# Which engine rounds the operand of two shifted norms, in a two-block Trainium2 kernel

### Which function is being tuned?

```python
def rmsnorm(x, g):
    xf = x.astype(jnp.float32)
    y = xf * lax.rsqrt(jnp.mean(xf * xf, axis=-1, keepdims=True) + EPS)
    return (y * g.astype(jnp.float32)).astype(x.dtype)

def modulate(h, shift, scale):
    return h * (1.0 + scale[:, None, :]) + shift[:, None, :]

def second_block(x, c, ...):            # x: 1 x 256 x 2048
    c_act = jax.nn.silu(c)
    for layer in range(2):
        if layer == 1:
            h_kv = modulate(rmsnorm(x, kv_norm_g), kv_shift, kv_scale)      # norm "x3", first result
            shared = nsa_shared_kv(h_kv, w_kv, ...)
        h = modulate(rmsnorm(x, norm_g[layer]), shift, scale)               # layer 0: norm "x2"; layer 1: "x3", second result
        out = s5_mixer(h, ...) if layer == 0 else nsa_mixer(h, ..., *shared)
        x = x + gate[:, None, :] * out
    return rmsnorm(x, final_norm_g)
```

### Which lines change?

In the norms with a shift ScalarE writes the whole value (not rounded) of the two tiles to where the low part will be. VectorE then makes the high part out of it, for both tiles in one operation of 128x512 from SBUF to SBUF, and subtracts as before. In the x3 norm ScalarE writes one of the two tiles of the second result, and VectorE the other, out of PSUM, between its rounding and its subtraction; it waits for ScalarE to be through with the bank first. The later ScalarE copy that rounds the second result waits for VectorE's step.

```diff
--- before.py
+++ after.py
@@ -585,6 +585,7 @@
         act_ready, trig_done, s5_ready = sem("c_act_ready"), sem("trig_done"), sem("s5_ready")
         act_steps, dve_steps, pool_steps = sem("act_steps"), sem("dve_steps"), sem("pool_steps")
         ang_ready, rope_ready = sem("ang_ready"), sem("rope_ready")
+        hn_whole = sem("hn_whole")
         mod_gain, gate_kept, gate_landed = sem("mod_gain"), sem("gate_kept"), sem("gate_landed")
         ssm_landed = [sem(f"ssm_in{b}_landed") for b in range(3)]
         ssm_prepared, ssm_u_ready = (sem("ssm_" + n) for n in ("prep", "u"))
@@ -1276,6 +1277,7 @@
 
             def local(step):
                 if step[0] == "hn":
+                    act.wait_ge(*read(SIDE[("norm", "x3", 2 * step[1] + 1)]))
                     part = slice(4 * step[1], 4 * step[1] + 4)
                     act.activation(r32(hnT[0][:, part, :]), hnT[1][:, part, :], ACT.Copy).then_inc(hn_hi, 1)
                 elif step[0] == "swap":
@@ -1506,13 +1508,17 @@
                     for c in range(2):
                         k = 2 * j + c
                         part = side_bank(n)[:, c * S:(c + 1) * S]
-                        ins = act.activation(r32(dst[0][:, k, :]), part, ACT.Identity, scale=gain[:, k:k + 1],
-                                             bias=0.0 if shift is None else shift[:, k:k + 1])
-                        if tag == "x3":
-
-                            gain2, shift2 = gains[:, 2, k:k + 1], modv[:, PIECES.index("nsa_shift"), k:k + 1]
-                            ins = act.activation(hnT[1][:, k, :], part, ACT.Identity, scale=gain2, bias=shift2)
+                        if shift is None:
+                            ins = act.activation(r32(dst[0][:, k, :]), part, ACT.Identity, scale=gain[:, k:k + 1], bias=0.0)
+                        else:
+                            ins = act.activation(dst[1][:, k, :], part, ACT.Identity, scale=gain[:, k:k + 1],
+                                                 bias=shift[:, k:k + 1])
                     ins.then_inc(rounded, 1)
+                    if tag == "x3":
+
+                        k = 2 * j
+                        act.activation(hnT[1][:, k, :], side_bank(n)[:, 0:S], ACT.Identity, scale=gains[:, 2, k:k + 1],
+                                       bias=modv[:, PIECES.index("nsa_shift"), k:k + 1]).then_inc(hn_whole, 1)
                 elif kind == "idx":
                     h = step[1]
                     act.wait_ge(*written(n))
@@ -1950,18 +1956,24 @@
                     tag, j = step[1:]
                     dst, gain, shift = NORM_TO[tag]
                     dve.wait_ge(rounded, ROUNDED[step] + 1)
-                    for c in range(2):
-                        k = 2 * j + c
-                        part, hi_k, lo_k = side_bank(n)[:, c * S:(c + 1) * S], dst[0][:, k, :], dst[1][:, k, :]
-                        if shift is None:
+                    if shift is None:
+                        for c in range(2):
+                            k = 2 * j + c
+                            part, hi_k, lo_k = side_bank(n)[:, c * S:(c + 1) * S], dst[0][:, k, :], dst[1][:, k, :]
                             ins = dve.scalar_tensor_tensor(out=r32(lo_k), in0=part, scalar=gain[:, k:k + 1], in1=as32(hi_k),
                                                            op0=ALU.mult, op1=ALU.subtract)
-                        else:
-                            did(dve.tensor_scalar(lo_k, part, gain[:, k:k + 1], shift[:, k:k + 1], ALU.mult, ALU.add))
-                    if shift is not None:
-                        did.wait()
-                        ins = dve.tensor_tensor(r32(both(dst[1], j)), both(dst[1], j), as32(both(dst[0], j)), ALU.subtract)
-                    ins.then_inc(done, 1)
+                        ins.then_inc(done, 1)
+                        return
+                    top_part, whole = both(dst[0], j), both(dst[1], j)
+                    did(dve.tensor_scalar(r32(top_part), whole, 1.0, None, ALU.mult))
+                    if tag == "x3":
+
+                        k = 2 * j + 1
+                        dve.wait_ge(hn_whole, j + 1)
+                        did(dve.tensor_scalar(hnT[1][:, k, :], side_bank(n)[:, S:2 * S], gains[:, 2, k:k + 1],
+                                              modv[:, PIECES.index("nsa_shift"), k:k + 1], ALU.mult, ALU.add))
+                    did.wait()
+                    dve.tensor_tensor(r32(whole), whole, as32(top_part), ALU.subtract).then_inc(done, 1)
                 elif kind == "turn_act":
                     dve.wait_ge(rounded, ROUNDED[step] + 1)
                     top_part, low_part = (act_tiles(x, step[1]) for x in actT)
```

### What does the profiler show before the change?

One profiled execution on the slowest core, in us unless ns is written; L12 is line 12 of the kernel. 1 busy time (PEld: TensorE's weight loads), 2 busy tenths in 40 slices (PEclk: granted clock), 3 DMA queues, 4 the chain that ended last, 5 costly groups with the idle time before them and its releaser, 6 DMA issues.

```text
span 3116.6 us, 47882 instructions
## 1 busy us (share of the span) xinstructions
PE 3049.4 (98%) x17388; PEld 2597.7 (83%) x17388; DVE 2186.7 (70%) x2859; ACT 1502.0 (48%) x2033; POOL 253.4 (8%) x322
## 2 busy tenths in 40 slices
PE   7999999999999998999999999899999999999998
PEld 7888888888888887888888888799998788888887
DVE  6778887667767766776756765899865657566675
ACT  6455444554444444444444444666544533455653
POOL 0000000015555520000000000000000000000000
PEclk9999999999999999999999999999999999999999
DMA  6677776658888875998879985455455478644445
GB/s 244 214 247 245 252 278 220 198 191 303 312 285 306 316 252 165 285 280 250 295 253 269 273 259 195 136 170 170 156 184 187 161 250 295 217 153 144 163 169 189
DMA packets 268328, 711.49 MB, mean 228 GB/s; under 512 B 26848, under 2 KB 119264, under 8 KB 266592
## 3 DMA queue, kind: packets, MB, share of 16 engines
q1 hardware_dynamic: 251328, 669.07, 64.5%
q10 hardware_dynamic: 10912, 24.96, 2.4%
q0 software_dynamic: 5888, 14.69, 1.3%
HBM read 696.03 MB, written 12.60 MB: 227 GB/s over the span
## 4 chain that ended last, share of the span: by engine, by line
PE 72%; POOL 7%; DMA 7%; DVE 3%; ACT 2%; issue 1%; ACTq 0%; DVEq 0%; SPq 0%; POOLq 0%
PE psum L819 45%; PE psum L800 9%; PE psum L781 7%; DMA ssm_kept<-work 3%; PE psum L783 3%; DMA work<-in_ssm_bc 3%; POOL work L2502 2%; POOL work L2486 1%; POOL work L2504 1%; POOL work L2492 1%; POOL work L2505 1%; PE psum L906 1%; DMA ring<-in_stream 1%; PE psum L833 1%; DVE ring_parts L2222 1%
## 5 line engine op out<-in xcount | busy, mean ns | idle before, releaser
L2222 DVE TENSOR_TENSOR ring_parts<-ring,hi_parts 128x1024 fp32r<-128x1024 f32 x1002 | 1209.3, 1238 | 438.5 <-ACT hi_parts L1341 433.1
L1341 ACT ACTIVATE hi_parts<-ring 128x1024 fp32r<-128x1024 f32 x1002 | 1029.0, 1058 | 754.7 <-DMA ring<-in_stream 729.4
L819 PE MATMUL psum<-hi_parts,arena_low_parts 128*128 128x512 f32 x3472 | 1109.5, 391 | 1.6 <-DVE ring_parts L2222 1.3
L819 PEld LDWEIGHTS psum<-hi_parts,arena_low_parts 128*128 128x128 f32 x3472 | 652.1, 188 | 139.8 <-issue 2.8
L819 PE MATMUL psum<-ring_parts,arena_low_parts 128*128 128x512 f32 x1888 | 734.9, 389 | 0.0
L819 PE MATMUL psum<-hi_parts,arena_high_parts 128*128 128x512 f32 x2224 | 730.9, 394 | 1.1 <-DVE arena_high_parts L1977 1.1
L819 PEld LDWEIGHTS psum<-hi_parts,arena_high_parts 128*128 128x128 f32 x2224 | 417.5, 188 | 91.2 <-issue 4.7
L819 PEld LDWEIGHTS psum<-ring_parts,arena_low_parts 128*128 128x128 f32 x1888 | 354.9, 188 | 72.1
L819 PE MATMUL psum<-ring_parts,arena_high_parts 128*128 128x512 f32 x960 | 373.7, 389 | 0.0
L781 PE MATMUL psum<-arena_low_parts,hi_parts 128*128 128x512 f32 x1024 | 367.7, 403 | 5.3 <-DVE arena_low_parts L1963 3.8
L783 PE MATMUL psum<-arena_low_parts,ring_parts 128*128 128x256 f32 x960 | 270.0, 281 | 0.0
(11 more groups left out here) (380 smaller groups left out, 2676.5 us busy)
## 6 DMA issues: line engine op xcount, KB each, us to landing
ring<-in_stream SPq DMA_DIRECT2D x1272, 512.0 KB, 4.5
ssm_kept<-work POOLq DMA_DIRECT2D x16, 512.0 KB, 7.2
arena_high<-ssm_kept ACTq DMA_DIRECT2D x11, 512.0 KB, 3.3
work<-ssm_kept ACTq DMA_DIRECT2D x5, 512.0 KB, 3.3
arena_high<-in_mem ACTq DMA_DIRECT2D x2, 1024.0 KB, 6.0
arena_high<-in_x ACTq DMA_DIRECT2D x1, 2048.0 KB, 12.3
a_wide<-early ACTq DMA_DIRECT2D x1, 2048.0 KB, 17.3
work<-in_ssm_bc POOLq DMA_DIRECT2D x64, 32.0 KB, 4.3
```

Of the source, the lines that this page charges most:

```text
L819: mm = pe.matmul(stream_bank(b + t), r32(x[part][:, kg * KG + kk, t * P:(t + 1) * P]), r32(cols), start=(kg == 0 and kk == 0 and n == 0), ...
L1341: act.activation(r32(hi[:, g % RING, cols]), ring[:, g % RING, cols], ACT.Copy).then_inc(hi_made, 1)
L2222: dve.tensor_tensor(r32(slot), slot, as32(hi[:, g % RING, cols]), ALU.subtract).then_inc(cut_done, 1)
```

### How long did it take before?

| what | value |
|---|---|
| median of three runs | 3120.73 us |
| profiled execution, its own time | 3118.39 us |
| span of its profile | 3116.6 us |
| TensorE (PE) busy | 3049.4 us, 98% |
| VectorE (DVE) busy | 2186.7 us, 70% |
| ScalarE (ACT) busy | 1502.0 us, 48% |
| mean granted TensorE clock | 0.993 |

### What was predicted before the run?

TensorE bounds the whole program, 98% busy, but waits for VectorE's subtraction in the last steps of both shifted norms. Gains of 0.8 us (x2) and 2.0 us (x3) sum to 2.8 us, giving 3118.0 us, range 3114.5 to 3121.5 us.

### What happened to the run time?

About level: a run takes 0.14% less time than it did.

| what | before | after |
|---|---|---|
| median | 3120.84 us (22 runs, 3116.11 to 3127.75) | 3115.56 us (22 runs, 3113.41 to 3118.62) |
| ratio of after to before, 95% interval | | 0.9986, [0.998, 0.9992] |
| profiled execution, its own time | 3118.39 us | 3113.41 us |
| span of its profile | 3116.6 us | 3111.6 us |

The kernel became faster by 0.14%, which is 4.4 us (0.0014 x 3120.84), with an interval of 2.5 to 6.2 us. The medians as they stand differ by 5.3 us; where the text says 4.4 us it goes by the ratio. The forecast was 2.8 us and 3118.0 us.

A forecast was written before the change was run, and what follows sets the result against it.

The forecast's parts named there:

- main term: x3 norm: first step 0.8 us sooner, seven steps at 0.17 us less; 2.0 us of the 2.8 us.
- 0.8 us for x2: x2 norm: eight steps end some 3 us sooner, of which 0.8 us is counted as arriving.
- VectorE sets the pace of x2: x2 norm: VectorE's step of 1.63 us falls to about 1.2 us with one SBUF operation replacing two out of PSUM.
- the two reasons: x2 norm, why only 0.8 us arrives: ScalarE waited for TensorE's transposes; its work behind the norm holds up the first chunk.
- ScalarE sets the pace of x3, VectorE does afterwards: x3 norm: four ScalarE operations, 1.8 us a step, become three, 1.35 us; VectorE then bounds at about 1.65 us.
- x3 term: x3 norm: 0.8 us from the first step and 1.2 us from seven more; all 2.0 us arrive.
- The slower side: x3 norm: added PSUM operation waits, VectorE's step exceeds 2 us, weight splits start later; about 3127 us, chance of slower 0.04.

### Why was the prediction right in direction and inside its range, and short in its main term?

**The main cause.** The kernel gained 4.4 us (ratio 0.9986, 0.998 to 0.9992), and the larger part of it, about 3 us, because each of the eight steps of the x3 norm, ahead of the sparse attention's keys and values, fell from 1.82 to 1.52 us and the first was ready 0.9 to 1.1 us sooner. The stretch from the norm's first transpose to its last subtraction went from 17.65 to 14.41 us, and TensorE waits for it. With the change made in x3 alone the kernel was 4.4 us faster too (1.6 to 7.2); with it made in x2 alone it was level (2.8 us to either side). The forecast was 2.8 us, from 0.8 us for x2 and 2.0 us for x3. Its range, 3114.5 to 3121.5 us, also held the time before, so that it held the result is weak evidence for the terms; they are judged below by the traces.

**VectorE sets the pace of x2, and its shortening mostly does not arrive: right, but one of the two reasons was wrong.** The forecast said that eight steps of x2 end 3 us sooner and 0.8 us of it arrive. The stretch from the first transpose to the last subtraction shortened by more, 4.56 us (16.88 to 12.32): a step came to 1.07 us and not 1.2 us, and the first subtraction, which the forecast left out, ended 0.58 us sooner. What arrived at a fixed matmul behind the norm was 1.17 us in the whole change and 1.14 us with x2 alone, against the trace of before, and 0.7 us against a second trace with the old x2 norm. One reason given was right: ScalarE's own work for the first state-space chunk, which took as long as before, became the end of the stage, and TensorE's wait for it rose from 1.38 to 3.31 us. The other failed: the forecast took ScalarE's waits for TensorE's transposes in the middle of the norm as a delay that a faster VectorE leaves in place. Before, they came to 2.84 us (0.53, 1.67 and 0.64 us); with VectorE's shorter steps there were none, and ScalarE was through with the norm 2.63 us sooner. The clock does not account for that: in the old norm with eight idle transposes added, where the clock did not fall in the middle, the waits still came to 2.35 us. In their place came a loss that the forecast did not have. After the longer wait TensorE ran 3.4 of its next 4 us at half clock, where before it ran at full clock. The first matmul of the chunk started 2.63 us sooner, measured from the norm's first transpose, and 1.46 us of that were gone at the fixed matmul, which came 3.50 us behind it before and 4.96 us after. That 0.8 us lay near the 1.2 us measured is in part luck: a loss that was assumed and one that was not foreseen changed places.

**ScalarE sets the pace of x3, VectorE does afterwards: right, and both halves are needed.** With the rounding from SBUF but all four ScalarE operations in a step, a step stayed at 1.82 us, VectorE idle for 0.67 us of it, and the kernel, with the x2 norm changed too, was no faster than before (3121.05 against 3120.8 us). With one ScalarE operation less but the two evaluations out of PSUM kept on VectorE, a step rose to 2.09 us and the stretch from first transpose to last subtraction to 19.57 us (3121.37 against 3120.42 us). The first half alone gives 0.54 us of that stretch (17.65 to 17.11), the second alone costs 1.92 us; the two together give 3.2 us.

**The size of the x3 term: the step that was mis-sized.** The forecast had 2.0 us: 0.8 us for the first step and 0.17 us for each of seven more, from a VectorE step of 0.43 + 0.54 + 0.69 us, given as about 1.65 us (the sum is 1.66 us). The step measured 1.52 us. Full durations were added, but the trace of before showed that a pair of independent operations of 0.54 us took 0.99 us and not 1.08 us, and a subtraction of 0.69 us was followed by the next start after 0.61 us. In the trace after, the rounding of 0.42 us was followed after 0.34 us, the PSUM operation of 0.54 us after 0.57 us and the subtraction after 0.61 us. Seven steps at 0.30 us and 1.1 us for the first make 3.2 us. Of the 1.1 us, 0.9 us lie between ScalarE's first operation and the end of the first subtraction; the other 0.2 us, from the first transpose to ScalarE's first operation, were also gained with the unchanged x3 norm behind the changed x2 norm and are not the change's in x3. For the x2 step of "about 1.2 us" the forecast shows no sum; its durations, 0.43 + 0.69, make 1.12 us, and the step measured 1.07 us.

**What the traces have beyond that is mostly the clock.** In the profiled executions x3's stage (from the norm's first transpose to one and the same matmul some 30 us later) was 4.10 us shorter, 0.9 us more than the norm itself, to its last subtraction. Before, TensorE was at half clock for 3.4 us in the tail of this norm (granted clock 0.50 from 2435.0 to 2438.4 us), and after it was not. But a kernel with the unchanged x3 norm (the change in x2 alone) also had full clock there, and its stage was 1.04 us shorter than before. So about 1 us of the difference between the two traces is not shown to be the change's. With tails at full clock on both sides, x3 gave 2.8 us (30.25 to 27.49, change in x3 alone) to 3.1 us (30.25 to 27.19, whole change). Together with 0.7 to 1.2 us from x2 this makes 3.5 to 4.3 us, inside the measured interval of 2.5 to 6.2 us.

The Trainium skill, page "TensorE: Matmul & The Clock Gate", section "What's actually happening", states that the phase in which the clock follows the activity varies from run to run of one kernel. The traces agree as far as two builds with the same x3 norm go: its tail fell to the low clock in one of the two (granted clock 0.50 against 1.00 from 2435.0 to 2438.4 us).

**The slower side did not come.** It had the added PSUM operation wait for ScalarE in every step and VectorE's step grow to over 2 us. In the whole change VectorE never idled for that wait (538 ns for one, 0.0 us idle before the eight of them), as ScalarE runs ahead. Nor did the splits of weights behind the norm start later: VectorE's first one started 17.57 us behind the norm's first transpose before and 14.33 us after.

**Why the rounding is cheap.** One operation of 128x512 from SBUF took 421 ns, one of 128x256 out of PSUM 538 ns. The Trainium skill, page "VectorE: DVE Perf Modes", section "Why PSUM operands drop a tier", states that the mode which doubles the rate by reading one operand through both SBUF ports is closed to an operand in PSUM, and that an fp32 operation then runs at the single rate. The trace agrees: twice the elements, from SBUF, took 0.78 of the time. The subtraction of 128x512, with two sources, took 692 ns.

What stays open: whether the change makes the fall of the clock in x3's tail rarer. It was seen in three of the five traces with an x3 step of 1.8 us or more and in neither of the two with 1.52 us, which is too few. And the totals of single executions scatter by several microseconds (22 runs of the kernel before lie between 3116.11 and 3127.75 us), in part from what lies outside the norms: of the 5.0 us between the two profiled spans 0.9 us were there before the x2 norm began, x2 gave 1.2 us and x3 4.1 us, and 1.2 us were lost again behind it. So the x2 part is known from the stages (1.1 to 1.2 us against before in three traces, nothing in a fourth), not from the totals.

### What carries over to other kernels?

Where two engines share the steps of a stage, write down each one's time for a step and change both so that the larger falls; here ScalarE had 1.8 us and VectorE 1.63 us, and relief of the one or the other alone gave no faster kernel. Take an engine's step from the distance of starts in the trace and not from the sum of durations, which was 0.13 us too long for three operations. A chain that becomes shorter ahead of another engine's fixed work only lengthens the wait there, and a longer wait of TensorE can be followed by matmuls at half clock that eat more of the gain.

### What did the runs show of the hardware?

- Durations of queued ScalarE operations grow while their pace does not: in x3 before they started 0.45 us apart throughout, while the time of one rose from 0.56 to 0.76 us. The pace is the price, not the duration.
- After TensorE had waited 3.3 us at the first state-space chunk, its granted clock fell to 0.50 about when the wait ended (from 0.3 us before to 0.5 us after), for 3.4 us in three traces and for 6.8 us in a fourth; after a wait of 1.4 us or less at the same place it stayed at 1.00 in three. With the 6.8 us nothing was left of the 1.2 us that the x2 norm gives otherwise (23.09 us to the fixed matmul, 23.02 us before).
- Eight transposes into a bank that is started anew afterwards filled a wait of TensorE without lengthening either norm (16.88 and 17.68 us from first transpose to last subtraction, 16.88 and 17.65 us before). In the one trace of this kernel the clock did not fall in the middle of the x2 norm, and the fixed matmul came 0.2 to 0.6 us sooner. That the transposes kept the clock up is not shown.
